# Rearranging the compression inputs on chip, an earlier load, and longer query stores in a sparse-attention layer on eight cores

### What is the reference?

```python
def compress_kv(kv, pos, w1, w2):                 # CMP_BLOCK 32, CMP_STRIDE 16, d 64
    kb = kv.reshape(b, s // CMP_STRIDE, CMP_STRIDE, g, d)
    blocks = jnp.concatenate([kb[:, o:o + n_cmp] for o in range(2)], axis=2)
    blocks = blocks + pos[None, None, :, None, :]
    flat = blocks.transpose(0, 1, 3, 2, 4).reshape(b, n_cmp, g, CMP_BLOCK * d)
    return jax.nn.gelu(flat @ w1) @ w2            # w1 [2048, 256], w2 [256, 64]

u = rms_norm(h, norm_mix_pre)
(q_n, kc_n, vc_n, ks_n, vs_n, kw_n, vw_n, g_n, q_s, k_s, v_s, gate_a, gate_b) = split(u @ w_in)
kc, vc = compress_kv(kc_n, ...), compress_kv(vc_n, ...)
o_a = nsa_attention(q_n, kc, vc, ks_n, vs_n, kw_n, vw_n, g_n, bias_nsa)   # 8 query heads
o_b = swa_sink_attention(q_s, k_s, v_s, sinks, bias_swa)                   # 8 query heads
# then gates, output projection, residual, MLP
```

### What does the change do?

The query projection reads the first 1024 own tokens from a tile that is loaded during block 30 of stage_a (the tile shares memory with stage_a's input buffers), and only the second half is loaded in stage_c. Its output goes through four PSUM banks instead of two (two of them are those of the hidden layer), and the query tensors in DRAM are laid out as [512, 2048], so that a store has runs of 1 KB; stage_d reads them in runs of 256 B. The compression's inputs are loaded into XR in the order of DRAM, and ScalarE and VectorE each copy one half into X2, in which the columns of a matmul lie next to each other. The loads of XR and of the first W1 start at the beginning of stage_c.

```diff
-    qn_d = scratch("qn_d", [64, 16, 8, 128])
-    qs_d = scratch("qs_d", [64, 16, 8, 128])
+    qn_d = scratch("qn_d", [512, 2048])
+    qs_d = scratch("qs_d", [512, 2048])
...
+        xq = [sbQ(f"xq{i}", [128, 8, 512], F32) for i in range(2)]
+        uq = [x[:].rearrange("p k n -> p (k n)").bitcast(BF16).rearrange("p (k n) -> p k n", k=8) for x in xq]
+        uq0_in = sem("uq0_in")
...
-            xt = [sbA(f"xt{i}", [128, 8, 512], F32) for i in range(2)]
+            xt = xq
...
+                    if tb == 30:
+                        SP.wait_ge(u_done, 8 * 31)
+                        SP.wait_ge(uo_out, 16 * 15)
+                        SP.dma_start(out=uq[0], in_=uo_d.ap()[:, :, 0:1024]).then_inc(uq0_in, 16)
...
-            uTo = sbC("uTo", [128, 8, 2048], BF16)
-            X2 = [sbC(f"X2_{i}", [128, 2, 1024, 4], BF16) for i in range(2)]
+            XR = [sbC(f"XR{i}", [128, 2, 1024, 4], BF16) for i in range(2)]
+            X2 = uq
...
-            p_q = [psC(f"p_q{i}") for i in range(2)]
+            p_q = [psC(f"p_q{i}") for i in range(2)] + p_h[1:3]
...
-                POOL.wait_ge(uo_in[3], 16)
-                for i in range(2):
-                    if i:
-                        for i2 in range(2):
-                            x2_load(POOL, i2)
-                        POOL.wait_ge(q_mm, 24)
-                    POOL.dma_start(out=W1[i], ...)   (and W2, posc)
+                x2_load(POOL, 0)
+                w_load(0)
+                x2_load(POOL, 1)
+                POOL.wait_ge(q_mm, 24)
+                w_load(1)
                 for i in range(2, 4):
                     x2_load(POOL, i)
...
-                for ob in range(4):
-                    SP.dma_start(out=uTo[:, :, 512 * ob:512 * ob + 512], in_=uo_d.ap()[:, :, 512 * ob:512 * ob + 512]).then_inc(uo_in[ob], 16)
+                for ob in range(2, 4):
+                    SP.dma_start(out=uq[1][:, :, 512 * ob - 1024:512 * ob - 512], in_=uo_d.ap()[:, :, 512 * ob:512 * ob + 512]).then_inc(uo_in[ob - 2], 16)
...
             def q_store(eng, n):
                 hp, ob = QT[n]
-                for b in range(2):
-                    dst = (qn_d if hp < 4 else qs_d).ap()[:, 4 * ob:4 * ob + 4, (2 * hp + b) % 8, :]
-                    eng.dma_start(out=dst, in_=qst[n % 4][64 * b:64 * b + 64, :].rearrange("p (j q) -> p j q", j=4)).then_inc(qst_out[n % 4], 16)
+                dst = (qn_d if hp < 4 else qs_d).ap()[128 * (hp % 4):128 * (hp % 4) + 128, 512 * ob:512 * ob + 512]
+                eng.dma_start(out=dst, in_=qst[n % 4][:]).then_inc(qst_out[n % 4], 16)
...
                 if i >= 2:
-                    eng.wait_ge(h_done, 4 * (i - 1))
-                for b in range(2):
-                    eng.dma_start(out=X2[i % 2][64 * b:64 * b + 64], in_=src[:, b]).then_inc(x2_in[i % 2], 16)
+                    for done in x2_done:
+                        eng.wait_ge(done, i - 1)
+                for b in range(2):
+                    eng.dma_start(out=XR[i % 2][64 * b:64 * b + 64], in_=src[:, b]).then_inc(x2_in[i % 2], 16)
+
+            def x2_ready(eng, i):
+                eng.wait_ge(x2_in[i % 2], 32 * (i // 2 + 1))
+                if i < 2:
+                    eng.wait_ge(q_mm, 16 * (i + 1))
+                else:
+                    eng.wait_ge(h_done, 4 * (i - 1))
+
+            def x2_order(i, u):
+                return X2[i % 2][:, 4 * u:4 * u + 4, :].rearrange("p l n -> p n l"), XR[i % 2][:, u]
...
# ScalarE (VectorE alike, with tensor_copy and the other half; inputs 2 and 3 are copied ahead of the gelus of 1 and 2)
+                    if n == 24:
+                        x2_ready(ACT, 0)
+                        ACT.activation(*x2_order(0, 0), AF.Copy).then_inc(x2_done[0], 1)
...
+                x2_ready(ACT, 1)
+                ACT.activation(*x2_order(1, 0), AF.Copy).then_inc(x2_done[0], 1)
...
# TensorE, hidden layer
-                            rhs = X2[i % 2][:, jp % 8 // 4, n0 + jp // 8:n0 + jp // 8 + n, jp % 4]
+                            rhs = X2[i % 2][:, jp % 8, n0 + jp // 8:n0 + jp // 8 + n]
...
# stage_d
-                                     in_=qn_d.ap()[:, j, 4 * g:4 * g + 4, :]).then_inc(qa_in[j % 2][g], 16)
+                                     in_=qn_d.ap().rearrange("(r d) t -> d r t", d=64)[:, 4 * g:4 * g + 4, 128 * j:128 * j + 128]).then_inc(qa_in[j % 2][g], 16)
...
-                    SP.dma_start(out=QS[p][:].rearrange("p g (r q) -> p (g r) q", r=4), in_=qs_d.ap()[:, j]).then_inc(swa_in[p], 16)
+                    SP.dma_start(out=QS[p][:].rearrange("p g (r q) -> p (g r) q", r=4),
+                                 in_=qs_d.ap().rearrange("(r d) t -> d r t", d=64)[:, :, 128 * j:128 * j + 128]).then_inc(swa_in[p], 16)
```

More of the change, by code:

```diff
@@ L574, in stage_c @@
             G = [[sbC(f"G{m}{i}", [128, 512], BF16) for i in range(2)] for m in range(2)]
-            p_q = [psC(f"p_q{i}") for i in range(2)]
             p_h = [psC(f"p_h{i}") for i in range(3)]
+            p_q = [psC(f"p_q{i}") for i in range(2)] + p_h[1:3]
             p_c, p_o, p_vo = psC("p_c", [128, 2]), psC("p_o"), psC("p_vo", [128, 4, 64])
-            uo_in = [sem(f"uo{i}_in") for i in range(4)]
+            uo_in = [sem(f"uo{i}_in") for i in range(2, 4)]
+            x2_done = [sem("x2_act"), sem("x2_dve")]
             q_mm, q_copied = sem("c_q_mm"), [sem("c_q_act"), sem("c_q_dve")]
@@ L593, in pool, with w_load @@
                         POOL.memset(G[m][i][:], 0.0).then_inc(g_zero, 1)
-                POOL.wait_ge(uo_in[3], 16)
-                for i in range(2):
-                    if i:
-                        for i2 in range(2):
-                            x2_load(POOL, i2)
-                        POOL.wait_ge(q_mm, 24)
-                    POOL.dma_start(out=W1[i], in_=w1c[i].ap().rearrange("(jp p) n -> p jp n", p=128)).then_inc(w_in[i], 16)
-                    POOL.dma_start(out=W2[i][:], in_=w2c[i].ap().rearrange("(hc p) d -> p hc d", p=128)).then_inc(w_in[i], 16)
-                    POOL.dma_start(out=posc[i][:], in_=posc_in[i].ap()).then_inc(w_in[i], 16)
+                x2_load(POOL, 0)
[3 more added lines that the diff above has]
+                w_load(1)
                 for i in range(2, 4):
                     x2_load(POOL, i)
+            def w_load(i):
+                POOL.dma_start(out=W1[i], in_=w1c[i].ap().rearrange("(jp p) n -> p jp n", p=128)).then_inc(w_in[i], 16)
+                POOL.dma_start(out=W2[i][:], in_=w2c[i].ap().rearrange("(hc p) d -> p hc d", p=128)).then_inc(w_in[i], 16)
+                POOL.dma_start(out=posc[i][:], in_=posc_in[i].ap()).then_inc(w_in[i], 16)
             def sp():
-                for ob in range(4):
-                    SP.dma_start(out=uTo[:, :, 512 * ob:512 * ob + 512], in_=uo_d.ap()[:, :, 512 * ob:512 * ob + 512]).then_inc(uo_in[ob], 16)
+                for ob in range(2, 4):
+                    SP.dma_start(out=uq[1][:, :, 512 * ob - 1024:512 * ob - 512], in_=uo_d.ap()[:, :, 512 * ob:512 * ob + 512]).then_inc(uo_in[ob - 2], 16)
                 for n in range(32):
@@ L612, in sp @@
                 for i in range(4):
-                    SP.wait_ge(qst_out[i], 32 * 8)
+                    SP.wait_ge(qst_out[i], 16 * 8)
             def q_store(eng, n):
                 hp, ob = QT[n]
-                for b in range(2):
-                    dst = (qn_d if hp < 4 else qs_d).ap()[:, 4 * ob:4 * ob + 4, (2 * hp + b) % 8, :]
-                    eng.dma_start(out=dst, in_=qst[n % 4][64 * b:64 * b + 64, :].rearrange("p (j q) -> p j q", j=4)).then_inc(qst_out[n % 4], 16)
+                dst = (qn_d if hp < 4 else qs_d).ap()[128 * (hp % 4):128 * (hp % 4) + 128, 512 * ob:512 * ob + 512]
+                eng.dma_start(out=dst, in_=qst[n % 4][:]).then_inc(qst_out[n % 4], 16)
             def x2_load(eng, i):
@@ L636, in act @@
                     if n >= 4:
-                        ACT.wait_ge(qst_out[n % 4], 32 * (n // 4))
-                    ACT.activation(qst[n % 4][:], p_q[n % 2][:], AF.Copy, scale=SCALE).then_inc(q_copied[0], 1)
+                        ACT.wait_ge(qst_out[n % 4], 16 * (n // 4))
+                    if n == 24:
+                        x2_ready(ACT, 0)
+                        ACT.activation(*x2_order(0, 0), AF.Copy).then_inc(x2_done[0], 1)
+                    ACT.activation(qst[n % 4][:], p_q[n % 4][:], AF.Copy, scale=SCALE).then_inc(q_copied[0], 1)
                 ACT.preload_act_table_set("gelu_apprx_tanh_and_others")
+                x2_ready(ACT, 1)
+                ACT.activation(*x2_order(1, 0), AF.Copy).then_inc(x2_done[0], 1)
                 ACT.wait_ge(g_zero, 4)
                 for i, (kv, g) in enumerate(KV):
+                    if i in (1, 2):
+                        x2_ready(ACT, i + 1)
+                        ACT.activation(*x2_order(i + 1, 0), AF.Copy).then_inc(x2_done[0], 1)
                     for nb in range(2):
@@ L658, in dve @@
                     if n >= 4:
-                        DVE.wait_ge(qst_out[n % 4], 32 * (n // 4))
```

(31 more changed lines are left out.)

### What does the profiler show before the change?

The page is one execution under the profiler, slowest core; times in us unless marked ns, Lnnn a source line. Parts: engine busy times, 40 slices in busy tenths (PEclk is TensorE's granted clock), DMA queues, the critical chain, the costliest instruction groups (busy, mean ns, idle before and its releaser), DMA issues.

```text
span 2898.9 us, 49271 instructions; the slowest of 8 cores (2887.0 to 2898.9 us)
## 1 busy us (share of the span) xinstructions
PE 2730.1 (94%) x16288; PEld 1450.6 (50%) x16288; DVE 939.6 (32%) x2302; ACT 1706.4 (59%) x1956; POOL 89.6 (3%) x185
## 2 busy tenths in 40 slices
PE   7999976997899999999999999999988998999998
PEld 3555542222334333333433333333347887888887
DVE  4776751003553333231321302121003454223322
ACT  4545430102578888889889898989962443223322
POOL 1000000001000000000000000000000000000000
PEclk9999997995999999999999999999999999999999
DMA  8899957315433323220210000000125444101100
GB/s 228 246 248 259 244 151 165 66 29 109 79 63 54 50 46 49 38 48 19 41 27 8 14 19 2 14 1 5 70 73 172 140 130 160 38 30 38 52 16 30
DMA packets 206558, 237.07 MB, mean 82 GB/s; under 512 B 95456, under 2 KB 184160, under 8 KB 196688
## 3 DMA queue, kind: packets, MB, share of 16 engines
q1 hardware_dynamic: 178288, 167.03, 20.2%
q0 software_dynamic: 27520, 63.85, 11.9%
q10 hardware_dynamic: 512, 3.05, 0.3%
HBM read 223.22 MB, written 73.20 MB: 102 GB/s over the span
## 4 chain that ended last, share of the span: by engine, by line
PE 83%; DMA 6%; SPq 3%; DVE 3%; issue 2%; ACT 2%; DVEq 0%; ACTq 0%
PE psS L949 22%; PE psO L966 19%; PE pG L1329 5%; PE psS L951 5%; PE p_h L701 4%; PE pZ L1352 4%; PE pU L1352 4%; PE pG L1243 3%; DMA xt<-xb 3%; PE pU L1329 3%; PE pZ L1268 2%; PE p_v L551 2%; PE pU L1255 2%; PE psM L992 1%; PE p_st L502 1%
## 5 line engine op out<-in xcount | busy, mean ns | idle before, releaser
L904 ACT ACTIVATE PT<-psS 128x1024 bf16<-128x1024 f32 x1216 | 1170.3, 1012 | 213.6 <-PE psS L951 190.5
L949 PE MATMUL psS<-QA,KT 127*128 127x512 bf16 (+1 forms) x2176 | 667.5, 378 | 2.9 <-ACT PT L904 1.9
L966 PE MATMUL psO<-PT,VAf 128*128 128x512 bf16 x2176 | 648.5, 379 | 6.6 <-DVE OT L1077 5.3
L1077 DVE CAST OT<-psO 65x512 bf16<-65x512 f32 x128 | 87.9, 687 | 863.0 <-PE psO L966 845.7
L966 PEld LDWEIGHTS psO<-PT,VAf 128*128 128x128 bf16 x2176 | 209.7, 98 | 271.8 <-issue 23.1
L949 PEld LDWEIGHTS psS<-QA,KT 127*128 127x128 bf16 (+1 forms) x2176 | 152.9, 96 | 353.3 <-issue 319.4
L453 DVE SCALAR_TENSOR_TENSOR uT<-xt,gn,rs 128x512 bf16<-128x512 f32 x256 | 172.5, 746 | 119.4 <-ACT rs L421 119.4
L410 ACT ACTIVATE sq<-xt 128x2048 bf16<-128x2048 f32 x64 | 121.5, 1916 | 86.1 <-DMA xt<-xb 86.1
L1329 PE MATMUL pG<-u,W1m 128*128 128x256 bf16 x1376 | 158.5, 273 | 0.0
L1518 DVE TENSOR_TENSOR GH<-yT 128x512 bf16<-128x512 bf16 x128 | 54.2, 424 | 316.6 <-ACT yT L1434 316.6
L951 PE MATMUL psS<-BS,ident 128*128 128x512 bf16 x384 | 152.8, 398 | 0.0
(11 more groups left out here) (197 smaller groups left out, 2930.1 us busy)
## 6 DMA issues: line engine op xcount, KB each, us to landing
xt<-xb SPq DMA_DIRECT2D x64, 1024.0 KB, 8.4
w_d<-w_m POOLq DMA_DIRECT2D x64, 256.0 KB, 4.2
xoE<-xT_own SPq DMA_DIRECT2D x8, 1024.0 KB, 5.4
W1m<-w_d POOLq DMA_DIRECT2D x2, 4096.0 KB, 25.0
ht_d<-xoE SPq DMA_DIRECT2D x8, 1024.0 KB, 5.9
KT<-w_d POOLq DMA_DIRECT2D x2, 4096.0 KB, 15.1
QA<-qn_d SPq DMA_DIRECT2D x88, 64.0 KB, 2.4
xoE<-ht_d SPq DMA_DIRECT2D x5, 1024.0 KB, 5.9
```

Of the source, the lines that this page charges most:

```text
L904: ACT.activation(probs(ps, pi), psS[q % 2][:, 0:ps.width(pi), :].rearrange("p a c -> p (a c)"), AF.Exp).then_inc(exp_done, 1)
L949: mm = PE.matmul(psS[q % 2][:, h2, :], lhsT, rhs, start=True, stop=not biased)
L966: mm = PE.matmul(psO[ps.idx % 2][:], v, pr[:, h2 * 512:(h2 + 1) * 512], start=(i == 0), stop=(i == ps.n - 1))
L1077: DVE.tensor_copy(OT[ps.idx % NOT][0:65, :], psO[ps.idx % 2][0:65, :]).then_inc(evacuated, 1)
```

### How fast was the old version?

| | |
|---|---|
| median of 3 runs | 3006.0 us (2901.26 to 3025.91) |
| profiled execution | 2900.72 us, span 2898.9 us on core 3 |
| spans of the 8 cores | 2887.0 to 2898.9 us, granted TensorE clock 0.969 to 0.971 |
| TensorE matmul busy | 2730.1 us, 94% |
| ScalarE busy | 1706.4 us, 59% |
| VectorE busy | 939.6 us, 32% |
| chain that ended last | PE 83%, DMA 6% |

### Faster or slower?

Faster: a run takes 0.61% less time than it did.

The changed kernel is faster by 0.6%: ratio to the kernel before 0.9939, 95% interval 0.9923 to 0.9955. The profiled execution took 2884.36 us (span 2882.8 us on core 1) where that of before took 2900.72 us. The forecast was 2830 us, a gain of 70 us; the gain was 16 to 18 us.

A forecast was written before the change was run, and what follows sets the result against it. TensorE was taken to bound the 220 us stretch between projection pass and attention. Columns -56, exposed copies +8, query projection -27, short reads +5 gave -70 us on 2900.7: 2830 us, range 2790 to 2925.

The forecast's parts named there:

- the price of the copies: Compression inputs put in order: eight half copies of 4096 elements, about 4 us each, two engines side by side, 8 us exposed.
- the strongest way to a slower kernel: Copies writing 2 KB apart take 28 us each, exposing 112 us, and attention reads add 25 us: 2955 us; slower: chance 0.05.
- the sum: Whole kernel: -56 + 8 - 27 + 5 = -70 us on 2900.7 us, giving 2830 us.
- The 8 us for exposed copies: Compression: of all the half copies only 8 us exposed, the later three pairs mostly hidden under matmuls.
- The ordered columns: Compression's hidden layer: 256 matmuls at 0.239 instead of 0.457 us each save about 56 us.
- The query projection: Start near 426 instead of 436.9 us, 61 us of matmuls, end about 500 against 527.4: a gain of 27 us.
- 13 us were allowed for waits: Query projection: 13 us added for loads sharing the DMA engines with stores and the low clock at the start.
- The attention's short reads: Stage_d reads queries in runs of 256 B instead of 1 KB, most hidden: 5 us added.

### Why was the prediction wrong?

The main cause: the copies that put the compression's inputs in order write neighbouring elements 2 KB apart, and so take 19.5 us on ScalarE and 10.9 us on VectorE. With nothing changed but the order in which they walk their elements, so that they write in a row and read every fourth element, they took 3.9 and 2.3 us, and the kernel 2831.9 us (2828.0 in another run) instead of 2884.4 us (2885.4). The copies as written cost 18.4 us more in the query projection (104.5 against 86.1) and 33.7 us in the compression (109.6 against 75.9), 52 us together, three quarters of the gain of 70 us that was forecast.

- **The step that failed: the price of the copies.** The forecast took 4 us for a half copy, from a ScalarE operation of 2048 elements that takes 1.91 us, and counted 8 us exposed of all. That row is an operation that reads and writes in a row; the size was right, the order of the write was left out. The copy took five times that, and where 8 us were counted for all copies, those with writes 2 KB apart cost 52 us more than those that write in a row. The forecast even named it as the strongest way to a slower kernel, writes 2 KB apart at seven times the time, a factor that no row showed, and gave it the 5% of that side. It was in between: enough to eat the gain, not to turn it. That the 2884 us lie inside the range of 2790 to 2925 us is owed to the width of the range, not to the sum.
- **Why it is ScalarE's copies above all.** In the first two rounds, where both start together, VectorE's copies are done 7 to 9 us earlier. ScalarE's copy is the longer one, and it stands in the same instruction stream as the gelus that free the banks of the hidden layer: TensorE waited 13.4, 8.9 and 9.0 us for them, and 15.2 us for evictions of the query projection behind the first copy. VectorE is not free of blame: its third and fourth copies start 8 to 9 us later and end together with ScalarE's, and in the fourth round the chain that ended last runs through VectorE's copy (604.18 us, 10.86 us long), because the bias that the next gelus add is copied behind it. A shorter copy on ScalarE alone would hardly have shortened that wait of 9.0 us; this follows from the order of the instructions and was not run.
- **A second price: the clock.** The compression before ran at granted clock 1.00 without an idle moment. After, with the waits, it was 0.82, and 16 matmuls behind a wait took 5.5 to 6.5 us instead of 3.45, that is, at first at 1.2 instead of 2.4 GHz (granted clock 0.50 to 0.57 in the last 5 to 8 us of the wait). Over the four waits that is 24.6 us instead of 13.8, some 11 us more. With the copies quick, the compression ran at 0.95. The 8 us for exposed copies had no such term.
- **The ordered columns: right.** The forecast of 56 us came from 0.457 us against 0.239 per matmul; the ordered ones take 0.22 (7.09 us for 32). Where the copies write in a row, the compression with the start of the attention takes 75.9 us instead of 127.6, a saving of 51.7 us net of the copies that fall into it, against 56 - 8 = 48 in the sum. With the copies taken out and the strided reads back, the kernel took 2884.8 us (2877 to 2906 over seven runs), about the time of the changed kernel: as written, the rearrangement gained and cost about the same.
- **The query projection: half right.** With the first tokens loaded early it was to start 11 us earlier. TensorE's idle time before it did fall by 11 us, from 19.08 to 8.17; that it started only 7 us earlier (429.5 against 436.9) is stage_a, which ended 3.5 us later on the core of this profile, and whose end differs by 6 us between the cores of the kernel before. Then 13 us were allowed for waits behind other loads and the low clock, for an end near 500 us; even without any copies it ended at 510.8 us. The loads of XR and W1, now started at the beginning of the stage, share the DMA engines with the stores: the first store takes 28.4 us, and TensorE waits 17.6 us for a free bank at the ninth tile, four banks and longer runs notwithstanding. With these loads held until tile 16 the store took 14.5 us and that wait 4.0 us, but the held loads then met later stores, and of the projection's 104.5 us only 11 were won (one run). The Trainium skill ("DMA: Bandwidth & Descriptors", Issuing engines are not separate DMA queues) says that transfers issued from different engines run on the same DMA engines and interleave. The 28.4 and 14.5 us agree with it.
- **The attention's short reads: no price.** 5 us were added for query loads in runs of 256 B. They land in 2.5 us (median; 2.4 before), the one on the chain takes 6.48 us instead of 6.38, and from the first attention matmul to the end the kernel takes 2239.2 us against 2243.9 (2244.6 without the copies, with the same short reads). That stage differs by more than 5 us between the cores of one execution, so neither a price nor a gain is shown.
- **The sum.** With only the order of the copies turned, the span is 2830.3 us. That this meets the forecast of 2830 is partly luck: the projection was 12 us too short in the forecast (86.1 measured there, 74 counted) and the start 3.6 us too early, the compression 4 us too long, and the attention took 5 us less instead of 5 more, which is within what that stage differs between cores.

On the copies, the Trainium skill ("SBUF — State Buffer", Door 1: The DMA port swizzle) says that the memory has lines of 16 bytes and that an access that crosses to a new line pays. The copies agree: writes 2 KB apart, 19.5 us; reads 8 bytes apart with writes in a row, 3.9 us. The same section of the Trainium skill lets bf16 stride up to 8 elements free. TensorE's reads do not agree: here a stride of 4 doubled a matmul, 0.457 against 0.22 us, and the measurement decides.

### What carries over to other kernels?

A copy that changes the order of elements has a choice which side is strided, and how far. Here writing in a row and reading 8 bytes apart was five times as fast as writing 2 KB apart. Price such a copy from a row with the same order of reads and writes, not from one with the same size. Before a copy is put on the engine that also frees a busy engine's buffers, ask what queues behind it: of each copy of some 19.5 us, 9 to 15 us came out as a wait of TensorE, and the low clock after each wait came on top. A load moved forward is not free where small stores are waited for; look at the landing time of the stores in the stretch that it moves into.

### What did the runs show of the hardware that was not expected?

- A copy of 128x4096 bf16 elements within the on-chip memory takes ScalarE 19.5 us when neighbouring elements are written 2 KB apart, and 3.89 us when they are written in a row and read 8 bytes apart. On VectorE it is 10.9 and 2.27 us.
- That same stride of 8 bytes in the read, which left both copies quick, makes a matmul of 512 columns take 0.457 us instead of 0.22.
- A store of 128 KB that lands in 2.2 us in the median took 28.4 us beside eight loads of 1 MB (of uo_d, WQ1, W1 and XR), and 14.5 us when the five of XR and W1 were held back.
